# Gated recurrence of a two-block network: the dense products beside it issued token tile by token tile among its steps

### Which function is being tuned?

```python
xn = rmsnorm(h, norm_g[i])
proj = xn @ w_in[i]                      # 1024 -> 4376 columns, split:
(hq, hf, hi, hgo, hz, nq, kcm, vcm, ksl, vsl, kwn, vwn, ngate, nz) = jnp.split(proj, split_points, axis=-1)
...
# gated recurrence, 4 heads of 128: S_t = diag(f_t) S_{t-1} + k_t v_t^T, o_t = S_t^T q_t
o_hg = hgrn2_chunkwise(heads(hq, 4), log_f, k_hg, heads(hi, 4))
o_hg = rmsnorm(o_hg, hgrn_onorm_g[i])
y_hg = o_hg * sigmoid(hgo) * silu(hz)
```

### What does the change do?

The main products from `go` on are no longer issued chunk by chunk but as parts, one token tile of one chunk each. `spread_in` deals the parts among the side steps. A table, NEEDED, gives four kinds of side step a weight, and each side step is preceded by that share of the product columns; steps without a weight (`hg_same`, `hg_kv`, `z_exp`) get none. Each part is emptied at its own place in the order, instead of four in a row, and `followed` and `sums_behind` work on parts. The ring of weight chunks goes by the first part of a chunk. The number of matmuls, passes and transfers is the same.

```diff
+NEEDED = {"hg_prep": 4.2, "hg_level": 2.3, "hg_out": 2.4, "z_gate": 2.1}
+
+
+def spread_in(main, side):
+
+
+    tiles = [(("part", step, tt), step[-1][2] * step[-1][4]) for step in main for tt in range(TT)]
+    work, columns = sum(NEEDED.get(step[0], 0) for step in side), sum(n for _, n in tiles)
+    out, sent, asked = [], 0, 0
+    for step in side:
+        asked += NEEDED.get(step[0], 0) * columns / work
+        while tiles and sent + tiles[0][1] / 2 < asked:
+            part, n = tiles.pop(0)
+            out.append(part)
+            sent += n
+        out.append(step)
+    return out + [part for part, _ in tiles]
...
-    s += merged_in(main[2:], side, 2)
+    s += main[2:4] + spread_in(main[4:], side)
...
-        if step[0] == "tm" and step[2] == step[3] - 1 and after[0] in ("hg_level", "hg_prep", "hg_same"):
-            out[i:i + 2] = after, step
+        if out[i][0] == "part" and out[i][1][2] == out[i][1][3] - 1 and after[0] in ("hg_level", "hg_prep", "hg_same"):
+            out[i:i + 2] = after, out[i]
...
-    i = next(i for i, step in enumerate(out) if step[:3] == ("tm", "nq", 3))
-    j = next(j for j in range(i, len(out)) if out[j][0] == "hg_level")
-    out.insert(j, out.pop(i))
+    for step in [x for x in out if x[0] == "part" and x[1][1:3] == ("nq", 3)][::-1]:
+        i = out.index(step)
+        after = next((j for j in range(i, len(out)) if out[j][0] in ("hg_level", "hg_kv", "hg_out")), i)
+        if out[after][0] == "hg_level":
+            out.insert(after, out.pop(i))
...
-            def product(step, names, rows, k_of):
+            def product(step, names, rows, k_of, tiles=range(TT)):
...
-                s = chunk(step)
-                for tt in range(TT):
+                s = chunk(step) if tiles[0] == 0 else number1[step] % SLOTS
+                for tt in tiles:
...
             def step_tm(step):
+                for tt in range(TT):
+                    tile_done(step, tt)
+
+            def step_part(step):
+                tile_done(*step[1:])
+
+            def tile_done(step, tt):
                 _, kind, i, n, _ = step
-                if i < n - 1:
-                    return
-                for tt in range(TT):
+                if i == n - 1:
```

More of the change, by code:

```diff
@@ L362, in groups_one @@
         return [((step[1], tt), (high + tt,)) for tt in range(TT)] if step[2] == 0 else []
+    if kind == "part":
+        _, (_, name, i, _, _), tt = step
+        return [((name, tt), (tt,))] if i == 0 else []
     if kind == "hg_prep":
@@ L407, in pieces, with begun_by @@
     return (0, 1) if (spec[0] == "w_out" and spec[1] >= HG) or (spec[0] == "w_in" and spec[3] == 3864) else (None,)
+def begun_by(step):
+    if step[0] == "part":
+        return step[1] if step[2] == 0 else None
+    return step if step[0] in ("fm", "tm", "c_hid") or step[0] == "fill" and len(step) == 3 else None
 def numbered(steps):
-    chunks = [s for s in steps if s[0] in ("fm", "tm") or s[0] == "c_hid" or s[0] == "fill" and len(s) == 3]
+    chunks = [begun_by(s) for s in steps if begun_by(s)]
     return {s: j for j, s in enumerate(chunks)}, [s[-1] for s in chunks]
@@ L933, in step_tm @@
                 product(step, [(kind, tt) for tt in range(TT)], rows, lambda k: k)
+            def step_part(step):
+                _, kind, *_ = step[1]
+                product(step[1], [(kind, tt) for tt in range(TT)], (xhi, xlo), lambda k: k, (step[2],))
             def step_fill(step):
@@ L1144, in tensor_one @@
             table = {"fill": step_fill, "turn_low": step_turn_low, "turn_high": step_turn_high, "rows": step_rows, "fm_low": step_fm_low,
-                     "fm": step_fm, "tm": step_tm, "p_turn": step_p_turn, "hg_prep": step_hg_prep,
+                     "fm": step_fm, "tm": step_tm, "part": step_part, "p_turn": step_p_turn, "hg_prep": step_hg_prep,
                      "hg_level": step_hg_level, "hg_same": step_hg_same, "hg_out": step_hg_out, "hg_turn": step_hg_turn,
@@ L1462, in scalar_one @@
                      "turn_low": step_turn_low, "turn_high": step_turn_high, "fm": step_fm,
-                     "forget_early": step_forget_early, "forget_late": step_forget_late, "tm": step_tm, "p_turn": step_p_turn, "hg_prep": step_hg_prep,
+                     "forget_early": step_forget_early, "forget_late": step_forget_late, "tm": step_tm, "part": step_part, "p_turn": step_p_turn, "hg_prep": step_hg_prep,
                      "hg_level": step_hg_level, "hg_out": step_hg_out, "hg_turn": step_hg_turn,
@@ L1468, in scalar_one @@
             for step in followed(steps1):
-                if step in number1:
-                    high_part(act, l, chunks1, ring1, number1[step] + HIGH_LEAD)
+                if begun_by(step):
+                    high_part(act, l, chunks1, ring1, number1[begun_by(step)] + HIGH_LEAD)
                 if step[0] in table:
```

2 lines of the change are left out of this document (1 added, 1 removed).

### What does the profiler show before the change?

One profiled execution on the slowest core, in us unless ns is written; L12 is line 12 of the kernel. 1 busy time (PEld: TensorE's weight loads), 2 busy tenths in 40 slices (PEclk: granted clock), 3 DMA queues, 4 the chain that ended last, 5 costly groups with the idle time before them and its releaser, 6 DMA issues.

```text
span 2822.0 us, 41633 instructions
## 1 busy us (share of the span) xinstructions
PE 2731.9 (97%) x13748; PEld 2286.9 (81%) x13748; DVE 1176.7 (42%) x2138; ACT 1271.7 (45%) x2187; POOL 1385.1 (49%) x1713
## 2 busy tenths in 40 slices
PE   8999899999999999999999999999999999999998
PEld 6889668788867878888888888888888788888887
DVE  4768752567775234422242321313442324242232
ACT  5554745655564543545443432424344544343233
POOL 4535444543544454454643655545455464365553
PEclk9999999999899999999999999999999999999999
DMA  5223113322301242233432333334223342233332
GB/s 152 72 51 87 26 31 90 87 72 57 92 9 45 83 113 70 83 102 100 120 98 60 110 100 90 97 97 114 70 82 101 96 125 90 65 107 102 93 97 97
DMA packets 270820, 242.47 MB, mean 86 GB/s; under 512 B 29376, under 2 KB 203648, under 8 KB 270592
## 3 DMA queue, kind: packets, MB, share of 16 engines
q1 hardware_dynamic: 267696, 235.12, 28.7%
q10 hardware_dynamic: 2896, 4.52, 0.5%
HBM read 237.51 MB, written 2.10 MB: 85 GB/s over the span
## 4 chain that ended last, share of the span: by engine, by line
PE 87%; DVE 5%; issue 4%; ACT 3%; POOL 0%; DMA 0%; DVEq 0%; ACTq 0%; POOLq 0%
PE bank L1988 11%; PE bank L1992 11%; PE bank L1991 11%; PE bank L1922 8%; PE bank L1925 8%; PE bank L1926 8%; PE bank L841 5%; PE bank L845 4%; PE bank L844 4%; PE bank L979 2%; PE bank L1877 2%; PE bank L891 1%; PE bank L827 1%; PE bank L894 1%; PE bank L895 1%
## 5 line engine op out<-in xcount | busy, mean ns | idle before, releaser
L2832 POOL TENSOR_TENSOR wlo<-raw,whi 128x256 fp32r<-128x256 f32 (+1 forms) x1616 | 1290.1, 830 | 1302.8 <-ACT whi L2137 1302.5
L2137 ACT CAST whi<-raw 128x1024 fp32r<-128x1024 f32 (+2 forms) x443 | 455.5, 1034 | 598.6 <-PE bank L1988 401.9
L1922 PE MATMUL bank<-xhi,whi 128*128 128x512 f32 x928 | 363.9, 392 | 1.6 <-DVE h L2524 1.6
L1926 PE MATMUL bank<-xhi,wlo 128*128 128x512 f32 x928 | 361.3, 389 | 0.0
L1925 PE MATMUL bank<-xlo,whi 128*128 128x512 f32 x928 | 361.1, 389 | 0.0
L1988 PE MATMUL bank<-whi,xhi 128*128 128x512 f32 x832 | 326.5, 392 | 3.9 <-DVE xlo L2415 3.9
L1992 PE MATMUL bank<-whi,xlo 128*128 128x512 f32 x832 | 324.0, 389 | 0.0
L1991 PE MATMUL bank<-wlo,xhi 128*128 128x512 f32 x832 | 323.8, 389 | 0.0
L841 PE MATMUL bank<-whi,xhi 128*128 128x512 f32 (+2 forms) x672 | 246.6, 367 | 5.5 <-DVE pT L1497 3.1
L844 PE MATMUL bank<-wlo,xhi 128*128 128x512 f32 (+2 forms) x672 | 242.2, 360 | 0.0
L845 PE MATMUL bank<-whi,xlo 128*128 128x512 f32 (+2 forms) x672 | 242.1, 360 | 0.0
(11 more groups left out here) (509 smaller groups left out, 4954.4 us busy)
## 6 DMA issues: line engine op xcount, KB each, us to landing
raw<-in_w_in SPq DMA_DIRECT2D x147, 512.0 KB, 3.7
raw<-in_w SPq DMA_DIRECT2D x132, 512.0 KB, 3.8
raw<-in_w_pg SPq DMA_DIRECT2D x16, 512.0 KB, 3.8
raw<-in_w_o SPq DMA_DIRECT2D x16, 512.0 KB, 3.8
raw<-in_xa_k SPq DMA_DIRECT2D x16, 512.0 KB, 3.9
raw<-in_xa_v SPq DMA_DIRECT2D x16, 512.0 KB, 3.8
raw<-in_xa_q SPq DMA_DIRECT2D x16, 512.0 KB, 4.0
raw<-in_xa_o SPq DMA_DIRECT2D x16, 512.0 KB, 3.8
```

The lines of the kernel that those rows point to most:

```text
L1922: mm = pe.matmul(o, wh, rhs[0][:, k, :], start=(k == 0), stop=False)
L1926: mm = pe.matmul(o, wl, rhs[0][:, k, :], start=False, stop=(k == KD - 1))
L2137: nc.scalar.copy(whi[:, j % SLOTS, 0:nk * cols], raw[:, j % SLOTS, 0:nk * cols]).then_inc(hi_split, 1)
L2832: ins = nc.gpsimd.tensor_tensor(wlo[:, s, part], raw[:, s, part], whi[:, s, part].bitcast(F32), ALU.subtract)
```

### How long did it take before?

| what | value |
|---|---|
| median of 3 runs | 2830.36 us |
| profiled execution, first to last instruction | 2822.0 us |
| granted TensorE clock, mean | 0.991 |
| TensorE busy | 2731.9 us, 97% |
| ScalarE, VectorE, GpSimd busy | 45%, 42%, 49% |

### What was predicted before the run?

TensorE was taken to bound the stage, with only its idle time and slow-clock loss, 18.2 us, to win. New waits, returns and clock of 25.8 less 18.2 added 7.6 to 2830.4: 2838.0 us, range 2820 to 2849.

### Faster or slower?

The kernel needs nearly the same time, 0.22% more.

The changed kernel takes 2835.28 us (median of 20 runs, 2832.75 to 2840.34), the kernel before beside it 2830.16 (20 runs). The ratio is 1.0022 with an interval of 1.0016 to 1.0029: slower by about 5 to 6 us. The prediction had 2838.0 us. The 0.22% of the ratio lies just past the 0.2% from which the prediction called a difference slower; 2835.28 itself lies just short of its 2836.0.

A forecast was written before the change was run, and what follows sets the result against it.

The forecast's parts named there:

- A: ScalarE's and VectorE's order puts new waits at the ends of the heads: 7.6 us slower, 2838.0; chance 0.43.
- Part 1: TensorE's existing waits in the stage, and the slow clock, all go in both layers: 18.2 us taken.
- the slow clock: Lower granted clock behind a long TensorE wait in head 2, expected again behind its output: 1.7 us per layer.
- Part 2: Places where a product follows a recurrence step rise from 20 to 36 per layer, 0.1 us each: 3.2 us more.
- Part 3: Head 0's turn, issued after three tiles of go instead of four, waits for kdec: 1.6 us per layer.
- Part 4: Between heads 0 and 1: head 1's turn waits 1.8 us, its level 0 0.8 (0 to 1.5); 2.6 per layer.
- the sum: Total: 12.9 us per layer of new waits, returns and clock, 25.8 in two layers, less 18.2: 7.6 us more.
- Part 5: Between heads 1 and 2: level 0 of head 2 waits 1.0 us (0 to 2), behind two z_exp on ScalarE.
- Part 6: Head 2's output waits 4.4 us behind three sums of nq; 6.1 per layer with the slow clock.
- Rival B: Ends of heads stay covered, new waits below 5.9 us per layer: faster, 2818.6 with none of them; chance 0.27.
- Rival C: VectorE, stretched by GpSimd, becomes the bound in head 2: 5.3 us more per layer, 2849; chance 0.12.
- Rival D: Waits move one for one; new waits about half those forecast cancel the gain: 2830; chance 0.18.

The follow-up runs named there:

- g1_cast: Changed kernel, with ScalarE's cast of a later chunk, behind which GpSimd begins its pieces, issued with a chunk's last tile instead of its first; ratio to before 1.0021.
- e2_gates: Changed kernel, with z_exp 0 and z_exp 1 moved from behind head 1's output to behind levels 0 and 1 of head 2; ratio to before 1.0013.
- p6_exp: Changed kernel, with z_exp 2 and 3 moved out of head 2 and its end, behind levels 0 and 1 of head 3; ratio to before 1.0028.
- e1_sum: Changed kernel, with VectorE's third sum of nq moved behind the states of head 2; 2826.9 us, ratio to before 0.9994.
- e4_all: Changed kernel with the edits of e1_sum and e2_gates, and six steps of heads 0 and 1 one or two tiles later; 2819.1 us, ratio to before 0.9968.
- b1_gate: Kernel before, whole chunks kept, with z_gate 1 moved from ahead of level 4 of head 2 to behind level 5; ratio to before 0.998.
- e6_best: e4_all with z_exp 2 and 3 behind levels 0 and 1 of head 3, and levels 1 to 3 of head 1 one tile later; ratio to before 0.9941.
- r1_returns: e4_all with seven more recurrence steps moved behind one tile each; 2828.7 us, ratio to before 1.0004.

### Why was the prediction right, and where it was wrong?

The forecast was A, slower by 7.6 us; measured are 8.0 in the stage and 5 to 6 in the time. The places of all five waits were right.

- **Part 1, what goes:** right in the places, a little high in size. None of the waits of the earlier trace rows is left; in layer 1 there is 0.64 at level 0 of head 3, where nothing was waited before. The 18.2 us held 1.7 per layer for the slow clock, but the 5 us of the earlier trace rows from which it was worked out include the wait of 0.80 itself. With 131.3 us for the work (see the slow clock, below) the kernel before loses 140.6 - 7.9 - 131.3 = 1.4 and 139.6 - 7.1 - 131.3 = 1.2 there, so that 17.6 could be won.
- **Part 2, the returns, 3.2 us:** wrong. The 0.1 of the first product was read rightly, but the step before it was not compared with one that has a step behind it. The net price is nothing measurable: 131.03 to 131.16 with 35 returns, 131.4 with 20. The counts, 20 and 36, were right.
- **Part 3, the start:** 1.6 predicted, 1.61 measured. That kdec is ready when it was holds; that the cast and GpSimd were part of its time (g1_cast) was not seen.
- **Part 4, head 1:** turn 1.8 predicted, 1.46 measured. The three tiles behind the output took TensorE 4.35 us instead of 4.2, and the square came 0.1 earlier. From the start of the first tile of go.3 (113.47), the square starts at 9.2 (9.3 predicted), the turn at 12.6 (12.7), and level 0 at 17.1 (17.1). The wait at level 0 was 1.55, and the sum took 0.8 of its own 0 to 1.5: that term was halved without a reason in the rows. The Trainium skill, "SBUF — State Buffer", section "SBUF: two separate sides", has VectorE with two SBUF operands and GpSimd lock each other out for a whole instruction. The trace agrees in the pace: VectorE's operations start 0.87 to 0.89 apart, like the pieces. The prediction weighed this rule down to 0.54 per operation, which is also what each lost (0.97, 0.95 and 0.94 against 0.42), only it was three operations and not half of them.
- **Part 5, level 0 of head 2:** 1.0 predicted, 1.75 measured, inside its 0 to 2. TensorE came when counted (13.8 after the start of the first tile of z.3), Kl 0.7 later than counted; one stretched Kl of 0.94 and a slower Ql of 0.52 are 0.6 of it. That the two z_exp are on the path, e2_gates shows.
- **Part 6, head 2's output:** 4.4 predicted, 4.15 measured. The path was the second tile's square, the decays of head 3 and the third tile; z_exp 2, which the sum counted in full, is worth 0.2 (p6_exp).
- **The slow clock:** 1.7 predicted behind head 2's output in each layer. With 131.3 us for the work (the stage less its waits is 131.05 to 131.5 in e1_sum, e4_all and b1_gate), layer 0 loses 144.1 - 10.5 - 131.3 = 2.3 and layer 1 144.05 - 11.2 - 131.3 = 1.6.
- **The sum:** waits and clock of after are 12.8 in each layer, 25.6 together, where 22.6 were predicted (25.8 less the 3.2 of the returns). Less the 17.6 that the change won, that is the 8.0. So the sum came out near by luck in its last 3 us: returns that cost nothing were counted at 3.2, and waits at the two levels 0, the wait in layer 1 and the clock were 3.0 larger than counted.

Rival B, faster by 12 us, is what this dealing gives once its late steps are moved (e6_best: 16 us by the time, 13.7 by the stages). Its condition, under 5.9 us of new waits per layer, holds there with 2.15; in the kernel as made it did not hold, with 8.9 us in parts 4 to 6 even without the clock. Rival C fell: no wait stands at a level in the middle of a head, where it would be. Rival D had the waits and the clock at about half of 12.9 per layer; 12.8 came.

What stays open: why the time grew by 5 to 6 us and the two stages by 8.0. The scatter outside the stage (2541.8 to 2550.1) is larger than the difference.

### What carries over to other kernels?

When steps are dealt more finely, check each consumer's chain on the engines that walk the same list. The average room of an engine said nothing here: VectorE stood idle 6 us in the very place for which TensorE waited 4. An operation of 0.7 us that waits for another engine holds back everything behind it, so what feeds the next matmul goes ahead of sums that nobody needs yet. Repair the late places one by one before judging the dealing: the same idea measured 0.2% slower as made, and 0.6% faster with four kinds of steps moved.

A cost at a boundary is read on both sides of it, from the start of the step before to the start of the step after the next.

### What did the hardware show unexpectedly?

- A float32r product behind a float32 step takes 0.31 us instead of 0.227, and starts 0.08 earlier than a float32 step would (0.81 against 0.89 behind a level). Together they cost nothing: fifteen more such places left the work of a stage at 131.03 to 131.16 us, against 131.4.
- VectorE operations of 256 columns with two inputs fall into step with GpSimd's pieces: 0.87 to 0.89 apart instead of about 0.34. Moving the pieces by a few us moved the loss to other operations at heads 1 and 2 and did not lower it there; at the start it took 1.6 us away.
- A wait of 3.05 us (level 0 of head 1 in r1_returns) was followed by the lower clock in layer 1 and not in layer 0, though the waits before it were the same within 0.02. The clock of 2 us behind it, in layer 0 and in layer 1:

```profile
132.00:134.00 2.00, 2.00 (x13) 1.82 (x14) 2.00 (x5) 0.64 (x1) 0.50 (x1) 1.00 0.21 36
...
617.00:619.00 2.00, 2.00 (x8) 1.71 (x8) 2.00 (x6) 0.68 (x2) 0.00 (x0) 0.50 0.50 131
```

The stage of layer 1 is 140.67 - 137.81 = 2.9 us longer for it. The pair of 2.50 and 0.80 in the kernel before brought it in both layers, and so did 4.15 in both layers of four kernels and 3.96 in both layers of p6_exp; waits up to 1.9 in the stage were not followed by it in any of these profiles.
